# Loading x1 and the last norm's factors later in the expert stage of a decoder layer

**Profiler page.** One profiled execution on the slowest core, in us unless ns is written; L12 is line 12 of the kernel. 1 busy time (PEld: TensorE's weight loads), 2 busy tenths in 40 slices (PEclk: granted clock), 3 DMA queues, 4 the chain that ended last, 5 costly groups with the idle time before them and its releaser, 6 DMA issues.

```text
span 1780.1 us, 31392 instructions
## 1 busy us (share of the span) xinstructions
PE 1719.6 (97%) x11882; PEld 1575.1 (88%) x11882; DVE 1408.6 (79%) x1998; ACT 854.3 (48%) x1084; POOL 528.3 (30%) x342
## 2 busy tenths in 40 slices
PE   7999999899999999999999999999979999999997
PEld 7999987799999999999999999997767667778876
DVE  7999997687966777777777776457878788999987
ACT  5544445444544444444444444355445445455544
POOL 0000000487880000000000000016877778744421
PEclk9999999999999999999999999999999999999999
DMA  7787777677777777767777777998999999999994
GB/s 267 266 279 254 254 255 249 257 249 237 252 246 249 244 237 238 243 234 244 236 237 244 242 233 241 360 322 288 344 360 358 344 366 361 374 410 398 395 327 143
DMA packets 171984, 504.52 MB, mean 283 GB/s; under 512 B 19200, under 2 KB 35712, under 8 KB 170368
## 3 DMA queue, kind: packets, MB, share of 16 engines
q1 hardware_dynamic: 132256, 427.08, 69.5%
q0 software_dynamic: 22528, 67.19, 10.0%
q10 hardware_dynamic: 17120, 9.35, 1.7%
HBM read 490.98 MB, written 79.69 MB: 321 GB/s over the span
## 4 chain that ended last, share of the span: by engine, by line
PE 72%; POOL 12%; issue 6%; DMA 5%; DVE 4%; ACT 1%; DVEq 0%; POOLq 0%; SPq 0%; ACTq 0%
PE psum L1395 19%; PE psum L1396 19%; PE psum L1397 19%; POOL sp_coef L577 8%; PE psum L1566 3%; POOL rows L571 3%; PE psum L1568 3%; PE psum L1567 3%; PE psum L1532 2%; DMA rows<-v_rows,sp_idx 2%; DVE w_lo L831 1%; PE psum L1439 1%; PE psum L1441 1%; PE psum L1440 1%; DMA row_late<-v_rows,sp_idx 1%
## 5 line engine op out<-in xcount | busy, mean ns | idle before, releaser
L616 ACT ACTIVATE w_hi<-raw 128x1024 fp32r<-128x1024 f32 x570 | 603.2, 1060 | 732.6 <-PE psum L1397 490.0
L1395 PE MATMUL psum<-xt_hi,w_hi 128*128 128x256 f32 x2944 | 827.6, 281 | 11.5 <-DVE xt_lo L845 9.6
L1396 PE MATMUL psum<-xt_lo,w_hi 128*128 128x256 f32 x2944 | 823.0, 280 | 0.0
L1397 PE MATMUL psum<-xt_hi,w_lo 128*128 128x256 f32 x2944 | 822.7, 279 | 0.0
L831 DVE TENSOR_TENSOR w_lo<-raw,w_hi 128x1024 fp32r<-128x1024 f32 x502 | 608.9, 1222 | 222.9 <-ACT w_hi L616 221.3
L1395 PEld LDWEIGHTS psum<-xt_hi,w_hi 128*128 128x128 f32 x2944 | 554.8, 188 | 12.6 <-issue 12.0
L1396 PEld LDWEIGHTS psum<-xt_lo,w_hi 128*128 128x128 f32 x2944 | 554.7, 188 | 0.0
L1397 PEld LDWEIGHTS psum<-xt_hi,w_lo 128*128 128x128 f32 x2944 | 554.6, 188 | 0.0
L571 POOL DMA_INDIRECT rows<-v_rows,sp_idx x103 | 147.5, 1432 | 740.0 <-PE psum L1397 653.5
L1566 PE MATMUL psum<-w_hi,c_hi 128*128 128x512 f32 x752 | 303.8, 404 | 33.4 <-DVE w_lo L831 24.9
L1568 PE MATMUL psum<-w_hi,c_lo 128*128 128x512 f32 x752 | 299.6, 398 | 0.0
(11 more groups left out here) (162 smaller groups left out, 1094.4 us busy)
## 6 DMA issues: line engine op xcount, KB each, us to landing
raw<-in_u_w_dram SPq DMA_DIRECT2D x256, 512.0 KB
raw<-in_v_w_dram SPq DMA_DIRECT2D x172, 512.0 KB
v_rows<-in_v_w_dram SPq DMA_DIRECT2D x128, 512.0 KB, 5.2
raw_late<-in_v_w_dram SPq DMA_DIRECT2D x84, 512.0 KB
raw<-in_w_in_dram SPq DMA_DIRECT2D x80, 512.0 KB
raw<-in_w_out_dram SPq DMA_DIRECT2D x32, 512.0 KB
raw<-in_w_q_dram SPq DMA_DIRECT2D x32, 512.0 KB
hid_spill<-hid ACTq DMA_DIRECT2D x7, 1024.0 KB, 15.4
```

Source lines behind the costliest of these rows:

```text
L616: nc.scalar.activation(parts_of(slot_u)[0][:, :], raw_of(slot_u), ACT.Copy).then_inc(hi_done, 1)
L1395: mm(dst, hi_w[:, sl], xt_hi[:, kk, :], start=st, stop=False)
L1396: mm(dst, hi_w[:, sl], xt_lo[:, kk, :], start=False, stop=False)
L1397: i = mm(dst, lo_w[:, sl], xt_hi[:, kk, :], start=False, stop=en)
```

**Timings so far.**

| what | value |
|---|---|
| time, median of 3 runs | 1785.86 us (1783.36 to 1786.16) |
| the profiled execution's own time | 1782.16 us |
| span in the profile | 1780.1 us |
| TensorE (PE) busy | 1719.6 us, 97% |
| VectorE (DVE) busy | 1408.6 us, 79% |
| ScalarE (ACT) busy | 854.3 us, 48% |
| GpSimd (POOL) busy | 528.3 us, 30% |
| chain that ended last | PE 72%, POOL 12%, issue 6%, DMA 5%, DVE 4% |

**Reference program.**

```python
h = x @ w_in + b_in                    # five column groups of 1024
a = silu(LN(causal_dwconv31(a_val * sigmoid(a_gate))))
s = sc_b * causal_dwconv3(sc_c * sc_h)
x1 = LN1(ALPHA * x + concat(a, s) @ w_out + b_out)
# PEER: per token and head, 16 of 16384 experts, chosen by product keys
q = x1 @ w_q
experts, g = top16(scores(q, sub_keys))
coef = gelu(x1 . peer_u[experts]) * softmax(g)
out = LN2(ALPHA * x1 + sum(coef * peer_v[experts]))
```

**Modification.** In SyncE's program for "down", `n` counts the units of the stage and `RAW` is 4. The load of x1 is issued ahead of the load of unit 160 where it was 64, and the two loads of the factors ahead of that of unit 176 where it was 104. The waits ahead of them are the same.

```diff
             for n, (g, j, h) in enumerate(DOWN_ORDER):
-                if n == 16 * RAW:
+                if n == 40 * RAW:
                     sp.wait_ge(x1_out, 16)
                     sp.wait_ge(hid_out, 16 * DUMPS)
                     sp.wait_ge(clo_done, 5)
                     sp.dma_start(res[:, :, :], x1_dram.rearrange("b p d -> p b d")).then_inc(res_in, 16)
-                if n == 26 * RAW:
+                if n == 44 * RAW:
                     sp.wait_ge(clo_done, 9)
                     for dst, src in ((ln2g, ln2_g), (ln2b, ln2_b)):
                         sp.dma_start(dst[:, :], src.to_broadcast([P, D])).then_inc(ln2_in, 16)
```

**Predicted.** It took GpSimd's gathers to carry the chain around x1's early load and TensorE to bound from 1540 us. An early gain of 7 us less a late loss of about 6 us left 1 us net: 1785 us, range 1778 to 1791.

**Outcome.** New time over old: 1.0037, so close to no change.

The changed kernel takes 1793.55 us (median of 22 runs, against 1786.63 us of 22 runs before); the ratio is 1.0037, with a 95% interval of 1.0021 to 1.0052, so 3.7 to 9.3 us are lost. Two of the 22 runs, far slower at a lower granted clock, are left out of the ratio. The profiled execution took 1789.25 us with a span of 1787.2 us. Every engine runs the same instructions in the same order as before, but for SyncE, whose three loads moved.

The account below looks back on a forecast made before the run.

Parts of the forecast that it names:

- early gain: Down stage around the two early loads, near 1315 and 1412 us: removing them was estimated to gain 7 us.
- late price: Stretch from 1540 us: the two moved loads, 10.4 us of DMA time with some 4 us hidden, lose about 6 us.
- 43 matmuls missing: Around the early loads: TensorE did 93 and 135 matmuls where 116 and 155 were due; 11 us at that pace.
- this pace for x1's load: Around x1's early load: the chain runs through GpSimd's gathers, which did not slow down, 19 instructions in 30 us.
- 6 us of delayed gathers: Around the factors' early load: GpSimd did 22 instructions where 26 were due, about 6 us.
- lead: Late stretch: TensorE feels only what exceeds the weight stream's lead, so some 4 us of the loads' 10.4 us hide.
- The last adds: End of the down stage: they need x1 only after 1720 us, later than the moved loads' issue.
- The rival course: Late weights cost TensorE 10.4 us plus a clock fall, early gain 4 us: 1792 us; slower by over 0.2% 0.29.

**Why the prediction was wrong.**

It forecast 1785 us, no measurable change, in a range of 1778 to 1791; the measured time was 1793.55 us, 0.37% slower than before.

**The main cause.** Both loads, 4 MB, were moved into a stretch in which the DMA engines and TensorE are full at once and were paid there nearly in full, and taking them out of the early place gave back nothing that could be measured. With both loads left early and repeated at the late places the kernel took 1793.15 us against 1785.3 us, ratio 1.0040 (1.0018 to 1.0062), level with the changed kernel's 1.0037. Between the 79th and the 124th of VectorE's 127 additions of gathered rows, a part of the stage that holds the late transfers but for the first 6 to 7 us after x1's issue, the changed kernel took 8.8 us more than the kernel before and the one with the loads repeated 9.4 us more. The DMA time of 4 MB at the 400 GB/s of that stretch is 10.4 us. From 1540 to 1640 us TensorE did 371 matmuls where it had done 420, with the DMA share at 1.02 in both.

The prediction was a sum of two terms, an early gain of 7 us less a late price of 6 us. Both were mis-sized, in the same direction.

**The early gain was overestimated; by its middle value this is the larger miss.** The prediction counted 43 matmuls missing around the early loads as 11 us and expected 7 us back. The kernel with both loads repeated has them early too and the changed kernel has not, and their times are level. The intervals of the two ratios leave some 5 us either way, which speaks against 7 us and not against a few. Such a dip in TensorE's rate was not a gain in waiting: when the loads went, TensorE did 25 and 21 matmuls more in the two stretches and 14 and 13 fewer in their neighbours, and from 1240 to 1540 us it did 1127 without the early loads and 1126 with them. Up to the last of the small gathers of activations the pace is GpSimd's. With one clearing of a spare column behind each of these 128 gathers, 2.4 us of net work that moves no data, the kernel took 2.3 us longer (ratio 1.0013, 0.9997 to 1.0029). With four, 12.8 us net, it took 12.5 us longer (ratio 1.0070, 1.0051 to 1.0090). The prediction named this pace for x1's load, but counted 6 us of delayed gathers for the factors' load from 22 instructions where 26 were due. With both loads early and repeated late that stretch had 25.

**The late price was mis-sized too.** The prediction had the 10.4 us of DMA time right and then took 4 us off, because ScalarE mostly waited for TensorE there and the stream seemed to have a lead. That left 6 us. The traces show 8.8 and 9.4 us for the pair, 3.0 us for x1 alone and 5.2 us for the factors alone, so the lead hid only one or two. About the factors' load a weight unit took 14.1 us to land against a median of 6.7 us, ScalarE waited 6.3 us for one, and VectorE and TensorE waited behind it. Afterwards TensorE was busy 50 of 50 us from 1640 to 1690 us, as it had been before, and could not catch up. That DMAs issued by different engines share the same 16 DMA engines and interleave is what the Trainium skill states in "DMA: Bandwidth & Descriptors", section "Issuing engines are not separate DMA queues". The trace agrees: SyncE's moved loads took their bandwidth from weights and gathered rows, at 399 GB/s where it had been 400. The Trainium skill gives, on the same page under "Specifications", a fabric ceiling of 435 GB/s; in this case the fullest five microseconds shown here ran at 419 GB/s.

**What held, and what was luck.** The last adds need x1 late enough: they start at 1724 us or later and never waited for it. The x1 load was issued near 1549 and the factors near 1585 us as forecast (1541.6 and 1582.3). The rival course gave 1792 us, by the whole 10.4 us of DMA time, a fall of the clock and an early gain of 4 us. Its net is nearly the measured one, and its reason for the price, weights that come too late, is what the factors' load shows. But its terms measured about 9 us and between nothing and some 5 us, so part of the closeness is luck. The fall of the clock was not shown to be the loads'. In the changed kernel it stood at 0.50 (1.2 GHz) from 1547 to 1552 us, after 3.3 us without work for TensorE, but with the factors alone moved, and no load issued there, it fell to 0.58 at the same place. Behind the late factors' load it stayed at 1.00 in the changed kernel and fell to 0.68 from 1605 to 1610 us in the one with the loads repeated.

**What stays open.** How much of the 3.7 to 9.3 us lost is price less a small gain: the traces' 8.8 us would fit with no gain at all and with one of 5 us. And x1 alone came out level in its timed runs (0.9997, 0.9976 to 1.0017), where its trace shows 3.0 us between those two additions, the very end of that interval, and 4.6 us from GpSimd's last small gather to the end of the span.

**What to carry to other kernels.**

Ask of both ends of a move which engine sets the pace there. Taking work from a resource that is only followed (here the DMA engines, while GpSimd paced) gave back nothing that could be measured, and adding it where that resource and the main engine were full together cost nearly its whole time, 9 of 10.4 us. A place behind the last gather, where the DMA share had room (0.80), cost 0.4 us for 2 MB. And judge a dip by markers on both of its sides and not by the rate inside it: what lay between two of VectorE's additions agreed within about 1 us over the kernels without a load there, while the place of one gather moved by 11.6 us in a kernel whose timed runs moved by 2.3 us. Before a stall is put down to the transfer beside it, look whether a kernel without the transfer has it too.

**What the runs showed of the hardware that was not expected.**

GpSimd's small indirect gathers (128 values each) took 0.94 us of GpSimd at the least, 0.96 us in the median and 1.35 us in the mean (172.5 us for 128), with 0.30 us between them. A clearing of 0.12 us placed behind one is mostly taken up by that gap: of 128 of them, 15.4 us busy, 13.0 us went into the gaps, and the time changed by 0.13% (0.03% less to 0.29% more). Four clearings of disjoint columns overlapped and took 0.26 us together.
